# Eight float32 weights copied once to bf16 in DRAM, and the weight tiles read from the copies

## The chip, the cores and the metric

The kernel runs on the 8 cores of one Trainium2 chip, one program for all of them, each with its own inputs. The time is the device time of the slowest core in microseconds (us). The engines of a core are TensorE (PE in the profile; PEld its weight loads), VectorE (DVE), ScalarE (ACT), GpSimd (POOL) and SyncE (SP). POOL and SP issue DMAs here: POOL on queue q0, SP on queue q1, and both are carried by the same 16 DMA engines of the core. In this kernel the DMAs that change the type on the way, from float32 to bf16, are all POOL's.

## The reference, cut to what matters

One layer of an encoder for 4 prompts of 4096 frames and 16 running streams of 32 frames, model width 1024:

```
mk, mv = mem_prompt @ w_k, mem_prompt @ w_v            # 256 memory tokens
rq, rk, rv, rg, sq, sk, sv = split(x @ w_in)           # 1024 x 3584
ro  = retention(rope(rq), rope(rk), rv) ; norm, times silu(rg)
so  = stick_breaking_attention(sq, sk, sv)             # 8 heads of 64, causal
x = layer_norm(alpha * x + concat(ro, so) @ w_o)
x = layer_norm(alpha * x + softmax_attention(x @ w_q, mk, mv) @ w_om)
x = layer_norm(alpha * x + conv_ffn(x; w_up, w_dn))    # 1024 x 5632, width-3 conv, 2816 x 1024
```

All inputs, the weights among them, lie in DRAM as float32. The matrix products are made in bf16.

## The kernel before

Each core has half of one prompt (17 tiles of 128 frames, or 16 and a tile of zeros) and two of the running streams. The program writes down a list of operations in order; each engine runs its own operations in that order, and a wait on a semaphore stands before an operation whose input or buffer another engine or a DMA has to finish. So each queue, POOL's and SP's among them, is strictly in order, and an operation that waits holds all that is behind it on its engine. A POOL DMA also waits for the DMA 16 issues earlier, whose semaphore it takes over. A `fence` is a small VectorE memset that waits for all users of a shared scratch area (ARENA) before its next layout.

The stages are, in order: constants, among them CONVP and USTS_IN, gathers of single 4-byte elements on SP; the memory phase (mk and mv from w_k and w_v, stored by SP through one staging buffer); the history phase, three groups of five tiles, which needs only four of the seven column blocks of w_in; four main groups of 5, 4, 4 and 4 tiles; and a last main group for the two running streams. A main group reads w_in (7 tiles), w_o (2), w_q (2), w_om (2), w_up (12) and w_dn (6). At the end of the last prompt group SP scatters conv_o, at the end of the running streams conv_s, both element by element.

A weight tile is 128 partitions x 8 x 512 bf16, 1 MB, and there are four buffers WS that go round (`wload`, L342 to L346). Each tile is one DMA on POOL's queue, which reads float32 rows of 512 elements and writes bf16. A tile that is used by several groups is read and converted anew in each. In the history phase a group's XB loads (the frames as bf16) come first on POOL, L561; two buffers XB go round, so the third to fifth wait for TensorE's transposes behind the group's fence. The four w_in tiles follow. Their first user is L491.

Of the kernel before, what the change touches and what calls it, by code (L numbers as in the profile page):

```python
# [8 lines left out]
BF16 = mybir.dt.bfloat16  # L9
# [4 lines left out]
D = 1024  # L14
NH_TILES = 15
NO_TILES = 17
DFF = 2816
# [167 lines left out]
def build_program(stop_after=None):  # L185
# [11 lines left out]
    nc = bass.Bass("TRN2", target_bir_lowering=False, dynamic_dma_scratch_size=8192)  # L197
    P = Prog()
# [19 lines left out]
    w_in = din("w_in", [D, 3584])  # L218
    w_o = din("w_o", [D, D])
    w_q = din("w_q", [D, D])  # L220
    w_k = din("w_k", [D, D])
    w_v = din("w_v", [D, D])
    w_om = din("w_om", [D, D])
    w_up = din("w_up", [D, 2 * DFF])
    w_dn = din("w_dn", [DFF, D])
# [35 lines left out]
    ws_b = [Buf("ws%d" % i) for i in range(4)]  # L261
# [76 lines left out]
    def fence():  # L338
        j = SMALL[:, 60:61]
        P.add("dve", lambda e: e.memset(j, 0.0), reads=[], writes=[arena_b], extra=False)  # L340

    def wload(src_view, nk=8, ncols=512):  # L342
        i = ws_rot.next()
        dst = WS[i][:, 0:nk, 0:ncols]
        P.dma("pool", lambda e: e.dma_start(out=dst, in_=src_view), writes=[ws_b[i]], extra=False)
        return i  # L346

    def wview(w, cb, nk=8, k0=0, ncols=512):
        return w.rearrange("(kc p) n -> p kc n", p=128)[:, k0:k0 + nk, cb:cb + ncols]

    def transposes(e, bank, src, ntok, nblk, src_step=128):
        ins = None
# [8 lines left out]
    def to_xt(xb_i, t, ntok, col0):  # L361
        bk = tp_rot.next()
        src = XB[xb_i]
        P.pe(lambda e: transposes(e, bk, src, ntok, 8), reads=[xb_b[xb_i], c_b], writes=[ps_b[bk]])
        dst = XT[:, :, col0:col0 + ntok]
        srcp = PSB[:, bk, :].rearrange("p (a b) -> p a b", a=8)[:, :, 0:ntok]
        P.dve(lambda e: e.tensor_copy(out=dst, in_=srcp), reads=[ps_b[bk]], writes=[xt_b[t]])
# [49 lines left out]
    with nc.allow_non_contiguous_dma(reason="tiny per-partition conv parameter gather"):  # L417
        for r in range(4):
# [3 lines left out]
                  writes=[c_b], extra=False)  # L422
# [14 lines left out]
    def mem_phase_prompt():  # L437
        fence()
        AR.reset()
        MEMB = AR.take([128, 2, D], BF16)  # L440
        MEMT = AR.take([128, 8, 256], BF16)
        STG = AR.take([128, D], F32)
        memb_b, memt_b, stg_b = Buf("memb"), Buf("memt"), Buf("stg")
        P.dma("pool", lambda e: e.dma_start(out=MEMB, in_=memp.rearrange("(c p) n -> p c n", p=128)),
              writes=[memb_b])
        for mc in range(2):
            bk = tp_rot.next()
            src = MEMB[:, mc, :]
            P.pe(lambda e, src=src, bk=bk: transposes(e, bk, src, 128, 8), reads=[memb_b, c_b], writes=[ps_b[bk]])
            dst = MEMT[:, :, mc * 128:(mc + 1) * 128]  # L450
            srcp = PSB[:, bk, :].rearrange("p (a b) -> p a b", a=8)
            P.dve(lambda e, dst=dst, srcp=srcp: e.tensor_copy(out=dst, in_=srcp), reads=[ps_b[bk]], writes=[memt_b])
        for wi, (w, outd) in enumerate(((w_k, mk_o), (w_v, mv_o))):
            for cbk in range(2):
                si = wload(wview(w, cbk * 512))
                for mc in range(2):
                    bk = pj_rot.next()

                    def f(e, si=si, mc=mc, bk=bk):
                        ins = None  # L460
                        for kc in range(8):
                            ins = e.matmul(PS[:, bk, :], MEMT[:, kc, mc * 128:(mc + 1) * 128], WS[si][:, kc, :],
                                           start=(kc == 0), stop=(kc == 7))
                        return ins
                    P.pe(f, reads=[memt_b, ws_b[si]], writes=[ps_b[bk]])
                    sg_ = STG[:, cbk * 512:(cbk + 1) * 512]
                    P.act(lambda e, sg_=sg_, bk=bk: e.activation(out=sg_, in_=PS[:, bk, :], func=AF.Identity),
                          reads=[ps_b[bk]], writes=[stg_b])
                    dsto = outd[cbk * 2:cbk * 2 + 2, mc * 128:(mc + 1) * 128, :].rearrange("h p d -> p h d")
                    srco = sg_.rearrange("p (h d) -> p h d", h=2)  # L470
                    P.dma("sp", lambda e, dsto=dsto, srco=srco: e.dma_start(out=dsto, in_=srco), reads=[stg_b],
                          writes=[mko_b])
# [70 lines left out]
        P.dve(lambda e: e.tensor_copy(out=S16[:, :], in_=S[:, :]), reads=[s_b], writes=[s16_b])  # L543

    def history_phase():
        for g0 in range(0, NH_TILES, 5):
            tiles = list(range(g0, min(g0 + 5, NH_TILES)))
            fence()
            AR.reset()
            KBF = AR.take([128, 5, 512], BF16)  # L550
            VBF = AR.take([128, 5, 512], BF16)
            T1 = AR.take([128, 512], F32)
            T2 = AR.take([128, 512], F32)
            SKB = AR.take([128, 512], BF16)
            kbf_b = [Buf("kbf%d" % i) for i in range(5)]
            vbf_b = [Buf("vbf%d" % i) for i in range(5)]
            t12_b, skb_b = Buf("t12"), Buf("skb")
            ropei = {}
            for li, t in enumerate(tiles):
                i = xb_rot.next()  # L560
                P.dma("pool", lambda e, i=i, t=t: e.dma_start(out=XB[i][:, :], in_=xh[t * 128:(t + 1) * 128, :]),  # L561
                      writes=[xb_b[i]], extra=False)
                to_xt(i, li, 128, li * 128)
            for cbk in (1, 2, 5, 6):
                si = wload(wview(w_in, cbk * 512))
                for li, t in enumerate(tiles):
                    bk = proj_tok(si, li, 128, li * 128)
                    if cbk == 1:
                        ri = rope_rot.next()
                        P.dma("sp", lambda e, ri=ri, t=t: e.dma_start(out=ROPE[ri][:, :], in_=ropeh[t]),  # L570
                              writes=[rope_b[ri]], extra=False)
                        rope(bk, 128, ri, KBF[:, li, :], kbf_b[li], T1, T2, t12_b, True)
                    elif cbk == 2:
                        P.dve(lambda e, li=li, bk=bk: e.tensor_copy(out=VBF[:, li, :], in_=PS[:, bk, :]),
                              reads=[ps_b[bk]], writes=[vbf_b[li]])
                        ret_state_update(KBF[:, li, :], VBF[:, li, :], 128, [kbf_b[li], vbf_b[li]], GL128)
                    elif cbk == 5:
                        P.dve(lambda e, bk=bk: e.tensor_copy(out=SKB[:, :], in_=PS[:, bk, :]),
                              reads=[ps_b[bk]], writes=[skb_b])
                        tb = tp_rot.next()  # L580
                        P.pe(lambda e, tb=tb: transposes(e, tb, SKB, 128, 4), reads=[skb_b, c_b], writes=[ps_b[tb]])
                        dst = KT[:, :, t * 128:(t + 1) * 128]
                        srcp = PSB[:, tb, 0:512].rearrange("p (a b) -> p a b", a=4)
                        P.dve(lambda e, dst=dst, srcp=srcp: e.tensor_copy(out=dst, in_=srcp),
                              reads=[ps_b[tb]], writes=[kt_b[t]])
                    else:
                        P.dve(lambda e, t=t, bk=bk: e.tensor_copy(out=VS[:, t, :], in_=PS[:, bk, :]),
                              reads=[ps_b[bk]], writes=[vs_b[t]])
# [677 lines left out]
    with nc.allow_non_contiguous_dma(reason="feature-major conv state gather"):  # L1266
        for s in range(2):
            for r in range(2):
# [2 lines left out]
                                                            allow_slow_non_contiguous=True),  # L1271
                      writes=[usin_b], extra=False)

    mem_phase_prompt()
    if stop_after != "mem":
        history_phase()
        groups = [[0, 1, 2, 3, 4], [5, 6, 7, 8], [9, 10, 11, 12], [13, 14, 15, 16]]
        for gi, g in enumerate(groups):
            tiles = []
            for li, ti in enumerate(g):  # L1280
                tiles.append({"ntok": 128, "nreal": 128, "col0": li * 128, "kind": "p", "blk": NH_TILES + ti,
                              "otile": (ti - 1) if ti >= 1 else None,
                              "xsrc": xo[ti * 128:(ti + 1) * 128, :], "rope": ropeo[ti],
                              "last": ti == 16})
            main_group(gi, tiles)
            if stop_after in ("g0",) or (stop_after is not None and stop_after not in ("prompt",)):
                break
        if stop_after is None:
            tiles = [{"ntok": 128, "nreal": 32, "col0": s * 128, "kind": "s", "seq": s, "otile": None,
                      "xsrc": xs[s], "rope": ropes} for s in range(2)]  # L1290
            main_group(4, tiles)
# [106 lines left out]
```

How the kernel before makes its waits and increments, by code:

```python
            def body(e):  # L135
                waited = {}
                def wait(s, v):
                    k = id(s)
                    if waited.get(k, 0) >= v:
                        return
                    waited[k] = v
                    e.wait_ge(s, v)
                for op in mine:
                    for j in sorted(op.deps):
                        d = ops[j]
                        if d.is_dma:
                            wait(dsem[d.eng][d.slot], d.val)
                        else:
                            wait(sem[d.eng], d.seq)
                    if op.is_dma:
                        if op.prev_val > 0:
                            wait(dsem[op.eng][op.slot], op.prev_val)
                        ins = op.fn(e)
                        ins.then_inc(dsem[op.eng][op.slot], 16)
                    else:
                        ins = op.fn(e)
                        if op.signal:
                            ins.then_inc(sem[op.eng], 1)
                if ename in NDMA_SLOTS:
                    for s, v in enumerate(self.dma_slot_val[ename]):
                        if v > 0:
                            wait(dsem[ename][s], v)
```

## Time and profile before

| | |
|---|---|
| median of two runs | 5347.96 us (5344.57 to 5351.34) |
| profiled execution | 5348.52 us, its span 5346.8 us on core 3, the slowest |
| busy shares | PE 52%, PEld 22%, DVE 35%, ACT 42%, POOL 5% |
| queues, share of 16 DMA engines | q0 (POOL) 195.58 MB, 27.2%; q1 (SP) 52.51 MB, 5.8% |
| DRAM | 423.29 MB read, 20.32 MB written |
| chain of waits, by engine | PE 23%, issue 21%, DVE 19%, ACT 18%, DMA 13%, SPq 3% |

The span is the time from the first to the last instruction; the profiled execution's own time has 1.7 us more around it. The chain of waits goes back from the last instruction and counts at each step what released it. A busy share is a mean over stages with different limits. The byte counts of a queue are of bytes written, so a tile that is converted on the way counts with its bf16 size.

### The profile page before, as it was taken

What the parts mean: (1) busy time and instruction counts of PE and PEld (TensorE: products, weight loads), DVE (VectorE), ACT (ScalarE), POOL (GpSimd) and SP (SyncE); (2) the same over time, 40 slices, a digit from 0 to 9 for tenths busy, and PEclk for the clock granted to TensorE, in tenths of its full rate; (3) what the DMA queues carried; (4) which work ended last, traced back from release to release, by engine and by line L of the source; (5) the groups of instructions that cost most, each with busy time, mean ns of one, the idle gap of its engine ahead of it and who ended that gap; (6) DMA issues with size and microseconds to landing.
All of it is one profiled execution on the core that took longest, in us unless ns stands there. A gap on an engine that the chain in (4) does not pass through costs nothing.

```text
span 5346.8 us, 55709 instructions; the slowest of 8 cores (5274.9 to 5346.8 us)
## 1 busy us (share of the span) xinstructions
PE 2772.4 (52%) x12896; PEld 1181.4 (22%) x12896; DVE 1882.9 (35%) x4306; ACT 2248.3 (42%) x4997; POOL 243.1 (5%) x299
## 2 busy tenths in 40 slices
PE   1555555546744554564555546445555473353551
PEld 0222112223312111222211122121111221132330
DVE  0434222335543223463322236332223372321251
ACT  0000598503403993140299704106996040084430
POOL 0000000000000000000000000000000000202010
PEclk8877897567867997686799968779999686655575
DMA  6553100042451002265100044540000356806289
GB/s 71 84 86 59 23 1 1 9 63 48 72 106 32 1 1 47 45 98 106 32 1 1 9 63 71 103 75 10 1 1 9 63 73 68 97 2 64 41 100 48
DMA packets 399034, 251.64 MB, mean 47 GB/s; under 512 B 190144, under 2 KB 385984, under 8 KB 398720
## 3 DMA queue, kind: packets, MB, share of 16 engines
q0 software_dynamic: 259632, 195.58, 27.2%
q1 hardware_dynamic: 139088, 52.51, 5.8%
q8 instruction: 119, 1.95, 0.1%
q14 instruction: 195, 1.60, 0.1%
HBM read 423.29 MB, written 20.32 MB: 83 GB/s over the span
## 4 chain that ended last, share of the span: by engine, by line
PE 23%; issue 21%; DVE 19%; ACT 18%; DMA 13%; SPq 3%; ACTq 1%; DVEq 1%; POOL 0%; POOLq 0%
ACT ARENA L622 10%; PE PS L491 6%; ACT ARENA L640 4%; PE PS L1243 3%; DVE ARENA L1188 3%; DVE ARENA L1196 3%; PE PS L354 2%; PE PS L1119 2%; DMA WS<-w_in 2%; PE PS L633 2%; PE PS L999 2%; DMA WS<-w_dn 2%; SPq L1222 1%; DVE X L403 1%; DVE X L404 1%
## 5 line engine op out<-in xcount | busy, mean ns | idle before, releaser
L649 DVE TENSOR_TENSOR ARENA<-ARENA 128x512 bf16<-128x512 bf16 (+1 forms) x1144 | 410.0, 358 | 1316.8 <-PE PS L636 934.5
L633 PE MATMUL PS<-ARENA,NEGU 128*128 128x512 bf16 (+1 forms) x1256 | 426.5, 340 | 784.7 <-ACT ARENA L624 602.7
L624 ACT ACTIVATE ARENA<-ARENA,ONEC 128x512 bf16<-128x512 f32 (+1 forms) x1256 | 768.0, 611 | 119.5 <-ACT ARENA L622 4.1
L622 ACT ACTIVATE ARENA<-PS 128x512 f32<-128x512 f32 (+1 forms) x1256 | 604.9, 482 | 442.7 <-PE PS L618 422.0
L640 ACT ACTIVATE ARENA<-PS 128x512 bf16<-128x512 f32 (+1 forms) x1256 | 588.1, 468 | 3.5 <-PE PS L636 3.5
L491 PE MATMUL PS<-WS,XT 128*128 128x512 bf16 x1544 | 481.4, 475 | 112.8 <-DMA WS<-w_in 46.6
L1156 PE MATMUL PS<-XT,WS 128*128 128x512 bf16 (+2 forms) x2112 | 401.0, 341 | 113.3 <-ACT ARENA L1172 91.6
L615 PE MATMUL PS<-ARENA,KT 128*128 128x512 bf16 (+1 forms) x1240 | 443.0, 357 | 4.3 <-DVE ARENA L923 3.3
L657 PE MATMUL PS<-ARENA,VS 128*128 128x512 bf16 (+1 forms) x1240 | 440.9, 356 | 6.8 <-ACT ARENA L640 3.7
L636 PE MATMUL PS<-ARENA,NEGO 128*128 128x512 bf16 (+1 forms) x1200 | 427.7, 356 | 0.0
L354 PE MATMUL PS<-C,ARENA 128*128 128x128 bf16 x832 | 100.3, 278 | 591.3 <-DVE ARENA L1087 101.4
L633 PEld LDWEIGHTS PS<-ARENA,NEGU 128*128 128x128 bf16 x1256 | 123.4, 98 | 1261.0 <-issue 1261.0
L354 PE MATMUL PS<-C,XB 128*128 128x128 bf16 x576 | 69.3, 299 | 516.7 <-DVE XB L408 294.8
L1243 PE MATMUL PS<-WS,ARENA 128*128 128x512 bf16 x836 | 201.3, 407 | 211.6 <-DMA WS<-w_dn 173.9
L397 ACT ACTIVATE SMALL<-SMALL,EPSLN 128x1 f32<-128x1 f32 x57 | 16.8, 294 | 624.2 <-DVE SMALL L396 624.2
L380 DVE SCALAR_TENSOR_TENSOR X<-X,PS 128x512 f32<-128x512 f32 x114 | 78.4, 688 | 520.9 <-PE PS L1243 335.1
L1156 PEld LDWEIGHTS PS<-XT,WS 128*128 128x128 bf16 x2112 | 185.9, 99 | 327.8 <-issue 186.0
L491 PEld LDWEIGHTS PS<-WS,XT 128*128 128x128 bf16 x1544 | 172.8, 116 | 357.3 <-issue 266.7
L354 PEld LDWEIGHTS PS<-C,ARENA 128*128 128x128 bf16 x832 | 69.5, 123 | 667.3 <-issue 667.3
L1170 ACT ACTIVATE ARENA<-PS 128x512 f32<-128x512 f32 (+2 forms) x308 | 135.1, 439 | 173.8 <-PE PS L1156 66.2
L1172 ACT ACTIVATE ARENA<-PS,CONVP 128x512 f32<-128x512 f32 (+2 forms) x308 | 188.8, 618 | 0.0
L1077 ACT ACTIVATE ARENA<-PS,SMALL 128x256 f32<-128x256 f32 x76 | 35.0, 472 | 362.0 <-DVE SMALL L1070 362.0
(139 smaller groups left out, 3132.7 us busy)
## 6 DMA issues: line engine op xcount, KB each, us to landing
WS<-w_up POOLq DMA_DIRECT2D x50, 1024.0 KB, 10.8
WS<-w_in POOLq DMA_DIRECT2D x47, 1024.0 KB, 15.6
WS<-w_dn POOLq DMA_DIRECT2D x20, 1024.0 KB, 12.6
ARENA<-lnp SPq DMA_DIRECT2D x30, 512.0 KB, 5.0
WS<-w_o POOLq DMA_DIRECT2D x10, 1024.0 KB, 9.0
WS<-w_q POOLq DMA_DIRECT2D x10, 1024.0 KB, 16.8
WS<-w_om POOLq DMA_DIRECT2D x10, 1024.0 KB, 23.4
X<-xo SPq DMA_DIRECT2D x17, 512.0 KB, 7.6
```

The lines of the kernel that those rows point to most:

```text
L354: ins = e.transpose(PSB[:, bank, i * 128:i * 128 + ntok], src[0:ntok, i * src_step:i * src_step + 128], IDENT[0:ntok, 0:ntok])
L491: ins = e.matmul(PS[0:ntok, bk, :], XT[:, kc, col0:col0 + ntok], WS[si][:, kc, :], start=(kc == 0), stop=(kc == 7))
L615: ins = e.matmul(PS[0:nk, zb, 0:nq], ktap, qap, start=True, stop=(msk is None))
L622: P.chain("act", [lambda e: e.activation(out=EXPZ[xi][0:nk, 0:nq], in_=PS[0:nk, zb, 0:nq], func=AF.Exp, scale=0.125), lambda e: e.activati ...
L624: lambda e: e.activation(out=SP[xi][0:nk, 0:nq], in_=EXPZ[xi][0:nk, 0:nq], func=AF.Ln, bias=ONEC[0:nk, :], scale=1.0)],
L633: ins = e.matmul(PS[0:nk, zb, 0:nq], NEGU8[0:nk, 0:nk], SP[xi][0:nk, 0:nq], start=False, stop=first, skip_group_check=True)
L636: ins = e.matmul(PS[0:nk, zb, 0:nq], NEGO8[:, 0:nk], R[:, 0:nq], start=False, stop=True, skip_group_check=True)
L640: P.act(lambda e: e.activation(out=AT[xi][0:nk, 0:nq], in_=PS[0:nk, zb, 0:nq], func=AF.Exp, scale=0.125), reads=[ps_b[zb]], writes=[tmp["a ...
L649: fr.append(lambda e: e.tensor_tensor(out=R[0:nk, 0:nq], in0=R[0:nk, 0:nq], in1=SP[xi][0:nk, 0:nq], op=ALU.add))
L657: P.pe(lambda e: e.matmul(PS[:, ob, 0:nq], vap, AT[xi][0:nk, 0:nq], start=first, stop=last), reads=kb["bufs"] + [tmp["at_b"][xi]], writes= ...
L1156: ins = e.matmul(PS[:, pb[pi], 0:n], WS[si][:, kc, ci * 128:(ci + 1) * 128], XT[:, kc, c0:c0 + n], start=(kc == 0), stop=(kc == 7))
L1243: ins = e.matmul(PS[0:ntok, bk, :], HT[:, ch, col0:col0 + ntok], WS[sl[ch // 8]][:, ch % 8, :], start=(ch == 0), stop=(ch == NCH - 1))
```

## The change

Each weight gets an internal bf16 tensor in DRAM. `convert` copies it there with DMAs on POOL's queue from DRAM to DRAM, 512 rows of the weight in each. `wload` reads its tiles from these copies and waits for all conversion DMAs of that weight. The conversions are issued at five places: w_k and w_v ahead of the memory phase, w_in behind it, and in the three history groups, each time behind the XB loads and ahead of the w_in tiles: w_o, w_q and w_om in the first, w_up in the second, w_dn in the third.

```
--- before.py
+++ after.py
@@ -339,14 +339,38 @@
         j = SMALL[:, 60:61]
         P.add("dve", lambda e: e.memset(j, 0.0), reads=[], writes=[arena_b], extra=False)
 
+    WBF = {}
+    wconv_b = {}
+    WSPEC = {"w_k": (w_k, D, D), "w_v": (w_v, D, D), "w_in": (w_in, D, 3584), "w_o": (w_o, D, D),
+             "w_q": (w_q, D, D), "w_om": (w_om, D, D), "w_up": (w_up, D, 2 * DFF), "w_dn": (w_dn, DFF, D)}
+    for wname, (wap, rows, cols) in WSPEC.items():
+        sc = nc.dram_tensor(wname + "_bf", [rows, cols], BF16, kind="Internal").ap()
+        WBF[id(wap)] = (wname, sc)
+        wconv_b[wname] = []
+
+    def convert(names):
+        for wname in names:
+            wap, rows, cols = WSPEC[wname]
+            sc = WBF[id(wap)][1]
+            step = 512
+            for r0 in range(0, rows, step):
+                r1 = min(rows, r0 + step)
+                b = Buf("conv_%s_%d" % (wname, r0))
+                wconv_b[wname].append(b)
+                P.dma("pool", lambda e, sc=sc, wap=wap, r0=r0, r1=r1: e.dma_start(out=sc[r0:r1, :], in_=wap[r0:r1, :]),
+                      writes=[b], extra=False)
+
     def wload(src_view, nk=8, ncols=512):
+        view, wname = src_view
         i = ws_rot.next()
         dst = WS[i][:, 0:nk, 0:ncols]
-        P.dma("pool", lambda e: e.dma_start(out=dst, in_=src_view), writes=[ws_b[i]], extra=False)
+        P.dma("pool", lambda e: e.dma_start(out=dst, in_=view), reads=wconv_b[wname], writes=[ws_b[i]],
+              extra=False)
         return i
 
     def wview(w, cb, nk=8, k0=0, ncols=512):
-        return w.rearrange("(kc p) n -> p kc n", p=128)[:, k0:k0 + nk, cb:cb + ncols]
+        wname, sc = WBF[id(w)]
+        return (sc.rearrange("(kc p) n -> p kc n", p=128)[:, k0:k0 + nk, cb:cb + ncols], wname)
 
     def transposes(e, bank, src, ntok, nblk, src_step=128):
         ins = None
@@ -543,6 +567,7 @@
         P.dve(lambda e: e.tensor_copy(out=S16[:, :], in_=S[:, :]), reads=[s_b], writes=[s16_b])
 
     def history_phase():
+        later = {0: ["w_o", "w_q", "w_om"], 5: ["w_up"], 10: ["w_dn"]}
         for g0 in range(0, NH_TILES, 5):
             tiles = list(range(g0, min(g0 + 5, NH_TILES)))
             fence()
@@ -561,6 +586,7 @@
                 P.dma("pool", lambda e, i=i, t=t: e.dma_start(out=XB[i][:, :], in_=xh[t * 128:(t + 1) * 128, :]),
                       writes=[xb_b[i]], extra=False)
                 to_xt(i, li, 128, li * 128)
+            convert(later[g0])
             for cbk in (1, 2, 5, 6):
                 si = wload(wview(w_in, cbk * 512))
                 for li, t in enumerate(tiles):
@@ -1271,7 +1297,9 @@
                                                             allow_slow_non_contiguous=True),
                       writes=[usin_b], extra=False)
 
+    convert(["w_k", "w_v"])
     mem_phase_prompt()
+    convert(["w_in"])
     if stop_after != "mem":
         history_phase()
         groups = [[0, 1, 2, 3, 4], [5, 6, 7, 8], [9, 10, 11, 12], [13, 14, 15, 16]]
```

The order of POOL's queue, first at the start of the program, before the change (C is the constants, memp the memory tokens, xh the history frames):

```order
L414 DMA C<-cb 128x1536
L444 DMA ARENA<-memp 128x2x1024
L345 DMA WS<-w_k 128x8x512 x2
L345 DMA WS<-w_v 128x8x512 x2
L561 DMA XB<-xh 128x1024 x5
L345 DMA WS<-w_in 128x8x512 x4
```

And the same place after it:

```order
L438 DMA C<-cb 128x1536
L360 DMA w_k_bf<-w_k 32x16384 x2
L360 DMA w_v_bf<-w_v 32x16384 x2
L468 DMA ARENA<-memp 128x2x1024
L367 DMA WS<-w_k_bf 128x8x512 x2
L367 DMA WS<-w_v_bf 128x8x512 x2
L360 DMA w_in_bf<-w_in 112x16384 x2
L586 DMA XB<-xh 128x1024 x5
L360 DMA w_o_bf<-w_o 32x16384 x2
L360 DMA w_q_bf<-w_q 32x16384 x2
L360 DMA w_om_bf<-w_om 32x16384 x2
L367 DMA WS<-w_in_bf 128x8x512 x4
```

Four copies now stand ahead of memp, two between the memory phase and the first XB loads, and six between those and the w_in tiles. The second shape number is the length of a piece in elements.

POOL's queue in the second and third history group, before:

```order
L561 DMA XB<-xh 128x1024 x5
L345 DMA WS<-w_in 128x8x512 x4
L561 DMA XB<-xh 128x1024 x5
L345 DMA WS<-w_in 128x8x512 x4
L718 DMA XB<-xo 128x1024 x5
```

And after:

```order
L586 DMA XB<-xh 128x1024 x5
L360 DMA w_up_bf<-w_up 176x16384 x2
L367 DMA WS<-w_in_bf 128x8x512 x4
L586 DMA XB<-xh 128x1024 x5
L360 DMA w_dn_bf<-w_dn 32x16384 x5
L360 DMA w_dn_bf<-w_dn 16x16384
L367 DMA WS<-w_in_bf 128x8x512 x4
L744 DMA XB<-xo 128x1024 x5
```

The copies of w_up and of w_dn stand between the fifth XB load and the first w_in tile of their group. The instructions of the other engines and their order are the same before and after.

## Rows read from the trace of the kernel before

**Rows 1.** Who waited for whom: us in total, times, longest.
```profile
PE PS L1243 <- DMA WS<-w_dn: 173.9, 7, 52.8
PE PS L491 <- DMA WS<-w_in: 46.6, 8, 6.9
DVE EPSLN L423 <- DMA CONVP<-convp: 40.5, 1, 40.5
PE PS L1037 <- DMA WS<-w_q: 31.4, 4, 8.6
PE PS L1156 <- DMA WS<-w_up: 14.9, 2, 14.0
```

**Rows 2.** DMA queues, 140 to 150 us: packets, MB, share of 16 engines.
```profile
q0 software_dynamic: 1575, 1.60, 109.4%
```

**Rows 3.** DMA queues, 1097 to 1108 us.
```profile
q0 software_dynamic: 1063, 0.53, 38.6%
```

**Rows 4.** DMA queues, 97 to 118 us.
```profile
q1 hardware_dynamic: 1911, 1.85, 26.5%
```

**Rows 5.** Stretch 130 to 158, cores 2 and 3; last: PEclk, DMA share, GB/s.
```profile
130.00:158.00 28.00, 14.17 (x48) 5.02 (x48) 13.13 (x35) 0.00 (x0) 0.00 (x0) 0.78 1.11 169
...
130.00:158.00 28.00, 14.32 (x53) 5.48 (x54) 11.81 (x31) 0.00 (x0) 0.92 (x2) 0.71 1.13 164
```

**Rows 6.** DMA queues, 44 to 76 us.
```profile
q0 software_dynamic: 4004, 4.30, 100.0%
q1 hardware_dynamic: 5897, 0.02, 18.6%
```

**Rows 7.** Timeline of POOL: start, us, instruction, idle before and its releaser.
```profile
43.16 0.70 POOL L444 DMA_DIRECT2D ARENA<-memp  x1 [40.90 <-DVE SMALL L340]
```

**Rows 8.** Chain of waits in order of time: start us, us, what.
```profile
47.70 35.77 DMA USTS_IN<-scv
83.53 6.28 DMA USTS_IN<-scv
90.39 6.44 DMA mk_o<-ARENA
...
126.28 13.00 DMA WS<-w_in
...
211.41 12.52 DMA WS<-w_in
...
297.35 12.44 DMA WS<-w_in
```

**Rows 9.** Timeline of VectorE at the fence behind the memory phase.
```profile
118.62 0.06 DVE L340 MEMSET SMALL<- 128x1 f32 x1 [64.55 <-DMA mv_o<-ARENA]
```

**Rows 10.** Timeline of TensorE at w_dn (groups 0, 3, last) and w_up.
```profile
1412.70 25.38 PE L1243 MATMUL PS<-WS,ARENA 128*128 128x512 bf16 x110 [13.43 <-DVE ARENA L1215]
1451.55 26.42 PE L1243 MATMUL PS<-WS,ARENA 128*128 128x512 bf16 x110 [13.47 <-DMA WS<-w_dn]
...
4442.96 21.01 PE L1243 MATMUL PS<-WS,ARENA 128*128 128x512 bf16 x88 [30.34 <-DMA WS<-w_dn]
4481.47 20.54 PE L1243 MATMUL PS<-WS,ARENA 128*128 128x512 bf16 x88 [17.49 <-DMA WS<-w_dn]
...
5194.75 7.69 PE L1156 MATMUL PS<-XT,WS 128*128 128x256 bf16 x56 [14.00 <-DMA WS<-w_up]
...
5261.19 12.00 PE L1243 MATMUL PS<-WS,ARENA 128*128 128x512 bf16 x44 [52.84 <-DMA WS<-w_dn]
5306.93 11.32 PE L1243 MATMUL PS<-WS,ARENA 128*128 128x512 bf16 x44 [33.75 <-DMA WS<-w_dn]
```

**Rows 11.** The last stretch: SP's timeline, then q0 from 5216 to 5270 us.
```profile
5215.83 91.62 SPq L1222 DMA_DIRECT2D conv_s<-USTS  x4
...
q0 software_dynamic: 3124, 3.13, 92.0%
```

## The prediction

> **What bounds the kernel now.** I read the page's chain of waits first (its shares stand in the table above): no engine carries the span, the chain runs through TensorE, ScalarE and VectorE in turn, and DMA ends 13% of it. Only part of that is weights. The view of who waited for whom says which: TensorE waits 173.9 us for w_dn tiles, 46.6 for w_in, 31.4 for w_q, 14.9 for w_up [rows 1]. That is 267 us in all, and it caps what faster weight tiles can give back to TensorE. The attention stages, which hold most of the span, load no weights, so the change does not touch them.
>
> How fast does a weight tile come now? In a stretch with little but w_in tiles on the queue, q0 moved 1575 packets in 10 us [rows 2]. A tile is 1024 packets (128 partitions x 8 rows of 512), 64 on each of 16 DMA engines. 1575/16 = 98 packets per engine in 10 us is 102 ns each, so a tile takes 6.5 us once the stream runs. Each packet reads 2 KB (float32) and writes 1 KB (bf16); the profile counts the written bytes.
>
> **What a copied tile costs.** A packet from the copies reads 1 KB and writes 1 KB. Two rows bound it. Where q0 carried mostly mk_o and mv_o pieces (1 KB read, 512 B written), it was 38.6% busy on 16 engines for 11 us over 1063 packets: 64 ns each [rows 3]. Where q1 carried 1 KB stores, 1911 packets took 26.5% of 16 x 21 us: 47 ns [rows 4]. I take 64 ns, the row of the same queue: 4.1 us a tile instead of 6.5, a gain of 2.4 us. Not half: packets have a price besides their bytes.
>
> **What the conversion costs.** The eight weights are split into pieces of 16384 elements: 64 KB read, 32 KB written, DRAM to DRAM. By the order's shapes each of 16 engines gets 8 pieces for w_k and w_v, 14 for w_in, 12 for w_o, w_q and w_om, 22 for w_up, 11 for w_dn: 67 together. No row of the kernel before shows a DRAM-to-DRAM cast. From below: if the write is hidden, a piece is 32 times the 2 KB read of [rows 2], 32 x 102 ns = 3.26 us. From above: if the write comes on top at the price of [rows 4], 32 x 47 ns more, 4.75 us. Both rows are near; I take the middle, 4.0 us, since reads and writes of neighbouring pieces can overlap in part while all 16 engines share one memory. The pieces then cost 32, 56, 48, 88 and 44 us, 268 us of a full queue.
>
> All eight cores convert at the same time. In the w_in stretch core 2 wrote 169 and core 3 164 GB/s [rows 5], that is 330 GB/s read by each. The Trainium skill (HBM Reference, Specifications) gives two cores one stack of 716 GB/s, some 358 for each; the trace lies just under it. If writes count against that share as reads do, 16 pieces of 96 KB would take 4.4 us by that figure, and the sum below would come to about 5500 us, an estimate from that page.
>
> **What of it is on the path.** q0 is served in order, so whatever is issued behind a copy waits for it.
>
> Start: the first fence falls at 42.5 us (POOL issues memp at 43.16, released by VectorE) [rows 7], because VectorE waits 40.5 us for CONVP [rows 1], four 4-byte gathers on SP's q1. The copies of w_k and w_v now run in that time. Does q1 get through beside them? While weight tiles streamed, q1 got 5897 packets to q0's 4004 [rows 6], about 1.5 small packets per q0 packet; a gather of the same kind, USTS_IN, took 35.77 us there and 6.28 alone [rows 8]. Alternating by packet, a gather of 352 packets per engine gains almost nothing beside pieces of 4 us: q1 is held until they are through. I take the held case. The fence moves by 32 to 75 us. Then memp (16 packets of 4 KB an engine at twice 102 ns, 3.3 us) and four tiles at 4.1 us: 95. The w_in copy, 56 us: 151. The rest of USTS_IN, some 8 us: 159. The eight stores of mk_o and mv_o stand behind USTS_IN on SP; from the first (90.39) to the next fence (118.62) they take 28 us [rows 8, 9]: fence at 187 instead of 118.6, **+69 us**.
>
> History: before, w_in is issued 7.7 us after that fence and the first tile lands 13.0 us later (126.28 + 13.00) [rows 8]. Now a conversion is issued at this place, behind the group's fifth XB and ahead of w_in, and TensorE has nothing else to do. Group one: 48 + 6 (a tile and 2 us of latency) - 13.0 = **+41**. Group two (w_up): 88 + 6 - 12.5 = **+81.5**. Group three (w_dn): 44 + 6 - 12.4 = **+37.6** [rows 8]. POOL waits on semaphores for the copies, but in order the DMA queue would hold these tiles anyway; that adds nothing. The copies of w_up and w_dn are done hundreds of us before their first use.
>
> Sum of the losses: 69 + 41 + 81.5 + 37.6 = **229 us**.
>
> **What comes back later.** w_in, first tile of five main groups: 2.4 us each, 12 us (the mean wait, 46.6/8 = 5.8, leaves room). w_q, four groups: 10. The second half of w_dn in groups 0 to 2 waits for two tiles issued together (13.47 idle) [rows 10], 112 packets an engine, 38 ns less each: 4.3 x 3 = 13. In group 3 TensorE stands 30.34 us, then 17.49, because three w_dn tiles are late and meet the small scatter of conv_o [rows 10]. Quicker tiles land before the scatter begins; what is left is VectorE's 13.4 us (what group 0 waits there for its last HT) and 9 us: 25 back. In the last group w_up is bound by DMA, 14.0 us idle at 5194.75 [rows 10]. Its end is conv_s, four scatters that SP issues over 91.62 us, and w_dn waits of 52.84 and 33.75 us [rows 10, 11]. Beside conv_s, q0 managed 3124 packets in 54 us, 92.0% busy: 254 ns each instead of 102 [rows 11]. Four of the six w_dn tiles would now land before conv_s begins. Of those 50 us I take 29 back, as conv_s itself remains. So 14 + 29 = 43. Together 12 + 10 + 13 + 25 + 43 = **103 us**.
>
> **Sum.** 229 - 103 = +126 on the profiled 5348.5 us (0.6 above the median): **5475 us**, +2.4%. With pieces at 3.26 us the same steps give 52 + 32 + 65 + 29.5 - 103 = +75, 5424; at 4.75 us, 85 + 50 + 98 + 46 - 103 = +176, 5525. Some 2% (107 us, so 5455) is what this measurement can tell from no change; the forecast's own range lies on both sides of it.
>
> **Rivals.**
>
> *Small packets get through.* If a long piece is cut up, q1 goes on beside it. The fence then hardly moves (+3), the tiles land by 65, the w_in copy ends by 121 and is hidden by the stores up to about 122: +6 instead of +69. With the copies after the fences as above, 166 - 103 = +63, 5411 us; with 3.26 us pieces +27, 5375. It decides if a piece holds q1 for less than about 0.3 us. For it: pieces so long appear in no row. Against: the 1.5 to 1 of [rows 6]. The Trainium skill (DMA: Bandwidth & Descriptors, Queues, rings and completion order) says that the engines change queues at packet borders, and in its section SWDGE vs HWDGE vs iDMA that a packet is preferably at most 4096 B; by the second, this rival holds. No run here shows a longer one. Chance 0.25.
>
> *Slow copies.* Writes into DRAM disturb reads, as beside conv_s: 254/102 = 2.5 times the price, 8.1 us a piece. Then 159 + 90 + 172 + 83 - 103 = +401, 5750 us. Against: those were 4-byte writes, these are 32 KB. Chance 0.08.
>
> *The tiles get no faster*, a packet having a fixed price near 100 ns: the losses stay, the 103 us don't come: 5578 us. Against: 64 ns for a 1 KB read. Chance 0.07.
>
> *Faster.* If the pieces go faster than any read shown here, at 2.2 us, and q1 gets through, the copies cost 79 us after the fences; all of the 267 us of weight waits would have to go, for 5160 us. TensorE's place in the chain is taken at once by VectorE or conv_s, so I give it 0.05.
>
> That leaves 0.55 for the forecast, of which 0.37 lies above 5455 us. Slower by over 2%: 0.37 + 0.08 + 0.07 + 0.02 of the first rival = 0.54; within: 0.41; faster: 0.05. The range runs from the first rival's low end, 5375, to just below the third, 5570.
>
> **What would show it.** The first w_in matmul of the three history groups at some 249, 415 and 539 us (before 139, 224, 310), each with an idle of some 50, 90 and 45 us ended by DMA of w_in_bf; the fence at 75, not 43; TensorE's w_dn waits down to about 90 us; and a w_in tile of about 4 us in the stream. A fence near 45 us speaks for the first rival. The forecast is wrong if a piece takes less than 3 or more than 5 us, or if the later waits shrink by much more than a third.

## The result: 3.6% slower, with the losses where they were forecast

| | before | after |
|---|---|---|
| median of the runs compared | 5352.31 us (10 runs) | 5551.16 us (11 runs, 5541.64 to 5577.43) |
| ratio, 95% interval | | 1.0359 [1.0333, 1.0385] |
| profiled execution, span | 5348.52, 5346.8 | 5546.54, 5544.8 (core 3) |

From the page of the changed kernel: queue q0, DRAM traffic, the chain's shares by engine.

```profile
q0 software_dynamic: 130336, 230.71, 21.0%
...
HBM read 322.10 MB, written 55.45 MB: 68 GB/s over the span
...
PE 23%; issue 21%; DVE 19%; ACT 17%; DMA 11%; another core or an unknown queue 6%; SPq 3%; ACTq 1%; DVEq 1%; POOL 0%; POOLq 0%
```

By these totals the change looks good: 101 MB less is read, q0 is busy 21.0% of the span instead of 27.2%, DMA has 11% of the chain instead of 13%. The loss is in an entry that is new: "another core or an unknown queue". It is the time for which the chain waits behind copies or behind transfers that they hold back. The chain after, in order of time (start us, us, what), up to main group 0:

```profile
8.33 33.08 DMA CF<-cf
...
45.28 7.53 DMA CONVP<-convp
...
66.02 15.85 DMA USTS_IN<-scv
82.30 87.10 another core or an unknown queue
169.46 5.91 DMA USTS_IN<-scv
175.96 6.20 DMA mk_o<-ARENA
...
217.15 58.97 another core or an unknown queue
...
351.69 106.14 another core or an unknown queue
...
533.48 53.38 another core or an unknown queue
```

The last three pieces end at the first w_in matmul of the three history groups (276.26, 457.96 and 586.99 us; before 139.42, 224.07 and 309.93). The four pieces of this kind sum to 305.6 us, where [rows 8] had USTS_IN and three w_in tiles of 12 to 13 us. TensorE's first w_in matmuls of main group 0, before and after (start us, us, the instruction; last: idle before and its releaser):

```profile
397.06 3.57 PE L491 MATMUL PS<-WS,XT 128*128 128x512 bf16 x8 [6.76 <-DMA WS<-w_in]
```

```profile
665.28 3.23 PE L515 MATMUL PS<-WS,XT 128*128 128x512 bf16 x8 [3.04 <-DMA WS<-w_in_bf]
```

They come 268.2 us later than before. From there to the end the kernel is 70.2 us faster: 268.2 - 70.2 = 198 us, the difference of the spans.

Who waited for whom after (us in total, times, longest), against [rows 1]:

```profile
PE PS L515 <- DMA WS<-w_in_bf: 231.7, 8, 106.3
PE PS L1269 <- DMA WS<-w_dn_bf: 129.1, 7, 35.2
DVE SMALL L340 <- DMA mv_o<-ARENA: 115.7, 1, 115.7
...
DVE EPSLN L447 <- DMA CONVP<-convp: 74.8, 1, 74.8
...
PE PS L1182 <- DMA WS<-w_up_bf: 15.1, 2, 10.3
PE PS L1063 <- DMA WS<-w_q_bf: 14.4, 4, 5.2
```

Of the waits compared here, three grew: w_in from 46.6 to 231.7, CONVP from 40.5 to 74.8, and the fence's wait for mv_o, 64.55 in [rows 9]. The later gain shows at w_q (31.4 to 14.4) and w_dn (173.9 to 129.1), and w_up kept its wait.

### The profile page after: what moved, and what is told of

It is laid out like the page before. It is cut to its first block, busy times and chain, and to the rows that moved or that the text cites. A ratio compares the mean times of both kernels' runs of the same rounds, so it can differ in the third digit from the quotient of the medians.

```text
span 5544.8 us, 55749 instructions; the slowest of 8 cores (5482.3 to 5544.8 us)
## 1 busy us (share of the span) xinstructions
PE 2764.7 (50%) x12896; PEld 1184.7 (21%) x12896; DVE 1882.9 (34%) x4306; ACT 2245.0 (40%) x4997; POOL 255.1 (5%) x319
## 4 chain that ended last, share of the span: by engine, by line
PE 23%; issue 21%; DVE 19%; ACT 17%; DMA 11%; another core or an unknown queue 6%; SPq 3%; ACTq 1%; DVEq 1%; POOL 0%; POOLq 0%
ACT ARENA L648 9%; PE PS L515 6%; ACT ARENA L666 4%; PE PS L1269 3%; DVE ARENA L1214 2%; DVE ARENA L1222 2%; PE PS L378 2%; PE PS L1145 2%; PE PS L659 2%; PE PS L1025 2%; DMA WS<-w_dn_bf 1%; DVE X L427 1%; DVE X L428 1%; PE PS L1063 1%
## 5 line engine op out<-in xcount | busy, mean ns | idle before, releaser
L515 PE MATMUL PS<-WS,XT 128*128 128x512 bf16 x1544 | 476.1, 471 | 294.6 <-DMA WS<-w_in_bf 231.7
L1269 PE MATMUL PS<-WS,ARENA 128*128 128x512 bf16 x836 | 201.3, 406 | 167.0 <-DMA WS<-w_dn_bf 129.1
L404 DVE SCALAR_TENSOR_TENSOR X<-X,PS 128x512 f32<-128x512 f32 x114 | 78.4, 687 | 471.8 <-PE PS L1269 294.7
L781 ACT ACTIVATE ARENA<-PS 128x512 bf16<-128x512 f32 x19 | 11.1, 596 | 551.6 <-PE PS L515 551.4
L378 PEld LDWEIGHTS PS<-C,ARENA 128*128 128x128 bf16 x832 | 70.2, 124 | 692.8 <-issue 692.8
```

The lines of the kernel that those rows point to most:

```text
L378: ins = e.transpose(PSB[:, bank, i * 128:i * 128 + ntok], src[0:ntok, i * src_step:i * src_step + 128], IDENT[0:ntok, 0:ntok])
L515: ins = e.matmul(PS[0:ntok, bk, :], XT[:, kc, col0:col0 + ntok], WS[si][:, kc, :], start=(kc == 0), stop=(kc == 7))
L1269: ins = e.matmul(PS[0:ntok, bk, :], HT[:, ch, col0:col0 + ntok], WS[sl[ch // 8]][:, ch % 8, :], start=(ch == 0), stop=(ch == NCH - 1))
```

## The experiments

Ratios are to the kernel before, measured anew beside the runs in three rounds: 5355.75 us beside the four runs made first, 5350.73 beside the other four, 5352.31 beside the changed kernel, so that times of different rounds can be compared to some 5 us. The four runs made first: the copies moved under group 0's attention, the start's copies kept, the short pieces, and the contiguous stores on the changed kernel. Their *theory*: copies ahead of w_in add their own time; copies and small transfers on q1 alternate packet by packet, so long pieces hold q1; the later gain is smaller than forecast because the element-wise scatters of conv_o and conv_s slow the w_dn tiles. *Rivals*: the copies cost wherever they stand, as memory is shared by all; piece length is not what holds q1; the tiles are simply little faster.

### The copies moved under group 0's attention

```
-    convert(["w_k", "w_v"])                       # and convert(["w_in"]),
-            convert(later[g0])                    # in the history groups
+        src = sc if wconv_b[wname] else w          # in wview: w until copied
+        if gi == 0:                                # behind w_o's wloads
+            convert(["w_q", "w_om", "w_up", "w_dn", "w_in", "w_o"])
```

> The copies of w_q, w_om, w_up, w_dn, w_in and w_o are issued behind the w_o tiles of main group 0, so that they run under its attention, which moves no data; w_k and w_v, the history and the first w_in and w_o tiles read float32 as before. Theory (the loss is only the place of the copies, ahead of tiles that TensorE waits for; from the first main group on the copies give back 70 us, the difference of the two profiled spans behind the first w_in matmul of main group 0): first fence near 43 us, first w_in matmul of main group 0 near 397 us as before, 59 pieces of 4.4 us done some 260 us after they are issued, attention of group 0 not longer, total 5270 to 5300 us. Rival 1 (copies into DRAM disturb what runs beside them): attention of group 0 longer by over 10 us and the total above 5300. Rival 2 (the 70 us come from elsewhere, tiles from copies give nothing): 5340 to 5360.

Measured: 5543.07 us, 1.0332 [1.0284, 1.038]: the total was missed. The start is undisturbed again (fences at 42.37 and 117.64 us), but the kernel is as slow as the changed one. VectorE waits 246.3 us for v_o, 192.9 of it at once, and 114.4 us for k_o; before 67.7 and 36.3 in all. These 257 us more, less the later gain of 70, are the 187 us that it loses to the kernel before (5355.75 us beside it). SP's timeline of this kernel (start, us, instruction):

```profile
526.95 210.84 SPq L909 DMA_DIRECT2D v_o<-ARENA  x32
740.25 96.36 SPq L938 DMA_DIRECT2D k_o<-ARENA  x32
```

Before, the same 64 stores take 26.08 and 21.13 us (from 530.75 on). The queues of this kernel from 560 to 740 us (packets, MB, share of 16 engines):

```profile
q0 software_dynamic: 768, 19.92, 99.3%
q1 hardware_dynamic: 682, 0.15, 0.7%
```

The copies were issued at 536.94 us, while the stores still stood on SP. 19.92 MB are 608 pieces of 32 KB, beside 682 small packets on q1: about one small packet gets through for each piece of a copy, so the stores now take the copies' time. The expectation missed the total because the place was not free of q1's work; that the copies cost what is held behind them is what the start showed too.

### The start's copies kept, the other five moved

The same edit with `["w_o", "w_q", "w_om", "w_up", "w_dn"]`, the copies of w_k, w_v and w_in left where they were.

> Of the changed kernel the copies of w_k, w_v and w_in stay at the start, the other five go under the attention of main group 0 (w_o's first tiles read float32). Theory (losses add: 85 us at the start, 52, 97 and 43 in the three history groups): second fence near 204 us as in the changed kernel, the three history waits for w_in down to under 5 us, first w_in matmul of main group 0 near 455 us (before 397, changed 665), total 5330 to 5350. Rival (the history waits are not the copies' but a queue that is behind from the start on): some of the waits of 59, 106 and 53 us stay, total above 5400.

Measured: 5555.42 us, 1.0358 [1.0306, 1.041], a miss as the one above and for the same reason: VectorE waits 270.6 us for v_o, 214.5 at once. But the steps ahead of that place can be read. TensorE's first w_in matmuls of the history groups and of main group 0 (last: idle before, its releaser):

```profile
217.77 6.47 PE L516 MATMUL PS<-WS,XT 128*128 128x512 bf16 x23 [4.47 <-DMA WS<-w_in_bf]
295.63 6.75 PE L516 MATMUL PS<-WS,XT 128*128 128x512 bf16 x23 [4.40 <-DMA WS<-w_in_bf]
375.22 7.83 PE L516 MATMUL PS<-WS,XT 128*128 128x512 bf16 x23 [4.16 <-DMA WS<-w_in_bf]
454.75 3.19 PE L516 MATMUL PS<-WS,XT 128*128 128x512 bf16 x7 [5.08 <-DMA WS<-w_in_bf]
```

Without copies in front of them the three idles of 59.10, 106.27 and 53.51 us are 4.47, 4.40 and 4.16, and main group 0 starts 210.5 us earlier than after the change (454.75 against 665.28). Against the kernel before, the first of the four is 78.4 us late, which is the start; then each group makes good some 7 us (71.6, 65.3, 57.7), which I put down to its four faster w_in tiles; it was not taken apart. So the losses add as the prediction added them.

### The copies held until the stores are out

The first experiment's edit, and the copies wait for the buffer that attention's first transposes fill, which VectorE does behind the v_o and k_o stores:

```
+    def convert(names, after=()):
+                      reads=list(after), writes=[b], extra=False)
+            convert(["w_q", "w_om", "w_up", "w_dn", "w_in", "w_o"], sqt_b)
```

> As e1_hidden, but the copies also wait for the last tile of the query projection of main group 0, so that they start with its attention, when the v_o and k_o stores of the projection are through. Theory (in e1_hidden and e4_start_only the copies' whole gain went into v_o stores held on SP's queue; copies cost nothing where SP's queue has nothing that is waited for): VectorE's wait for v_o from 246 us back to some 65, w_in matmuls of main group 0 from 397 us, attention of group 0 of the same length, copies done some 260 us after their start near 595 us, total 5270 to 5300. Rival 1 (copies slow TensorE or ScalarE in attention as well, by the memory or the clock): group 0's attention over 10 us longer, total above 5310. Rival 2 (bf16 tiles give nothing back): 5340 to 5360.

Measured: 5281.59 us, 0.9853 [0.9804, 0.9903], as expected: the gain is under 2%, but its interval lies wholly below 1. SP's timeline of this kernel, then its queue q0 from 596 to 840 us:

```profile
534.76 26.72 SPq L909 DMA_DIRECT2D v_o<-ARENA  x32
563.88 21.02 SPq L938 DMA_DIRECT2D k_o<-ARENA  x32
```

```profile
q0 software_dynamic: 1013, 26.38, 97.8%
```

The stores take 26.72 and 21.02 us again. The copies are issued from 599.87 on and fill q0 until about 880 us, and no compute engine of this core waits for a DMA in that time. From main group 0's first w_in matmul to its first w_o matmul, with the attention between them, the median of the eight cores is 628 us, before 626. This settles the first rival: the copies cost nothing where no DMA is waited for. The 71 us below the kernel before (5281.59 - 5352.31; 69 against the 5350.73 measured beside it) are the later gain by itself, 70.2 in the changed kernel.

### Short pieces

```
-            for r0 in range(0, rows, step):        # 512 rows, whole width
+            for r0 in range(0, rows, 1024):
+                for c0 in range(0, cols, 512):     # 512 columns: 2 KB read, 1 KB written
```

> The changed kernel with the copies made in column blocks of 512, so that a piece is 2 KB read and 1 KB written instead of 64 and 32 KB; places and bytes are the same. Theory (long pieces hold SP's small transfers, the price goes by bytes): CF, 33 us in the changed kernel, lands in under 5 us; CONVP still shares the queue for the first copies, so the first fence falls from 77 to some 65-70 us; USTS_IN gets 1.5 packets through for each piece, so the second fence falls from 204 to 170-185; the history groups' waits of 59, 106 and 53 us stay within 10%; total 5515 to 5535. Rival 1 (piece length does not matter for the small queue, only the time until the copies are done): CF stays at some 30 us, the fences at 77 and 204, total 5545 to 5560. Rival 2 (a piece has a price of its own besides its bytes): history waits longer by over 20%, total above 5580.

Measured: 5570.23 us (median of three runs), 1.0394 [1.0341, 1.0446]; VectorE's fences at 76.08 and 205.76 us. They did not move, so this part of the theory falls, and the total was missed. The queues of this kernel from 100 to 140 us:

```profile
q0 software_dynamic: 4100, 4.14, 93.5%
q1 hardware_dynamic: 4097, 0.02, 13.6%
```

The two queues do alternate, one packet for one. 4097/16 = 256 small packets per engine in 40 us are 156 ns for each pair. So a gather of 352 packets per engine takes some 55 us beside 1 KB pieces, and before it took 35.77 us beside cast tiles [rows 8], which is 352 x 102 ns, the price of the packets that it alternated with. What passes during the copy is not enough to matter, whatever the piece's length. Only a transfer of few packets gains: CF took 12.81 us here. From 360 to 440 us q0 wrote 108 GB/s, with long pieces 114 from 355 to 450: to some 5%, a copy is priced by its bytes. The waits of the first and the third history group grew all the same, 59.10 to 68.18 us and 53.51 to 61.03, more than the tenth expected; why is open.

### Contiguous stores of conv_o and conv_s

```
-  out=conv_o[r, :].rearrange("(c p) -> p c", p=128), in_=USTATE[:, :, r]
+  out=conv_o[r, :].rearrange("(p c) -> p c", p=128), in_=USTATE[:, r, :]   # conv_s likewise
```

> The changed kernel, but conv_o and conv_s are written in contiguous runs of 44 elements for each partition instead of element by element (their elements land in another order than the reference's). Theory (the later gain fell short, 70 instead of 103 us, since 4-byte scatters, the core's own and its neighbour's on the same memory, hold up the w_dn and w_up tiles of the last two groups): waits of TensorE for w_dn_bf fall from 129 to 60-80 us on the slowest core, the 15 us for w_up_bf vanish, the last fence no longer waits for conv_s, total 5440 to 5480. Rival 1 (these waits are the tiles' own transfer time): w_dn waits above 110, total above 5520. Rival 2 (only the core's own queue counts): the wait for w_up_bf, during which this core has no scatter, stays near 15 us.

Measured, on the changed kernel: 5467.70 us, 1.02 [1.0149, 1.025], 83 us less than with the scatters (5551.16). The waits of this kernel for w_dn:

```profile
PE PS L1269 <- DMA WS<-w_dn_bf: 47.5, 5, 10.5
```

The wait falls from 129.1 to 47.5 us, the wait for w_up is gone, 15.1 us more; together, 97 us, that covers the 83. So much of these waits was the scatters', not the tiles' own transfer.

> The kernel before, with conv_o and conv_s written in contiguous runs of 44 elements (another order of their elements than the reference's); weights are read as float32. Theory (the 4-byte scatters cost the kernel before about as much as the changed one, and most of the w_dn wait of 173.9 us is theirs): w_dn waits 60 to 90 us on the slowest core, w_up waits under 5, total 5255 to 5285; against e2_flat behind the first w_in matmul of main group 0, bf16 tiles are then worth 60 to 80 us without any scatter. Rival (float32 tiles are late by their own length): w_dn waits above 110, total above 5300.

The same edit in the kernel before: 5253.76 us, 0.9804 [0.9755, 0.9854]; w_dn waits 81.3 us instead of 173.9. The scatters cost the kernel before some 97 us (5350.73 measured beside it), more than the 71 us that the copies give where they cost nothing. From main group 0's first w_in matmul to the end, this kernel takes 4857 us (394.7 to 5251.4) and the one with copies 4782 (667.3 to 5449.4): without the scatters bf16 tiles are worth 75 us.

### Contiguous reads of CONVP and USTS_IN

```
-  in_=convp[r, :].rearrange("(c p) -> p c", p=128)
+  in_=convp[r, :].rearrange("(p c) -> p c", p=128)     # scv and USTS_IN likewise
```

> The changed kernel with the constants CONVP and USTS_IN read in contiguous runs of 44 elements for each partition (their elements end up in another order, so the convolution's values differ from the reference): 8 small packets on each DMA engine for each of the eight gathers instead of 352. Theory (SP's queue and the copies share the DMA engines packet by packet, so the start is lost to the number of small packets that come late, 2816 on each engine): the first fence falls from 77 to 45-50 us, USTS_IN is through before the w_in copy begins, the second fence falls from 204 to 140-160, total 5490 to 5515. Rival (SP's queue gets nothing until the copies are done, however few its packets): the first fence near 50, the second above 180, total above 5520.

Measured, on the changed kernel: 5511.50 us, 1.0292 [1.023, 1.0353]. VectorE's fences, then SP's timeline of this kernel:

```profile
54.36 0.06 DVE L340 MEMSET SMALL<- 128x1 f32 x1
165.48 0.06 DVE L340 MEMSET SMALL<- 128x1 f32 x1 [99.80 <-DMA mv_o<-ARENA]
```

```profile
73.60 77.85 SPq L495 DMA_DIRECT2D mk_o<-ARENA  x4
```

The fences came 22 and 38 us earlier, both a little later than expected. The first is still late because CF, which the edit leaves alone, is held as in the changed kernel (SP goes on behind it at 42.19 us), the second because the stores of mk_o take 77.85 us beside the w_in copy, 13.81 before the change: stores on q1 are held as the gathers were.

### Both gains together

The copies held as above, and conv_o and conv_s turned on TensorE (a float32 transpose into PSUM), so that they are stored in rows of 128 elements:

```
+  ins = e.transpose(PS[0:44, 7, k*128:(k+1)*128], src, IDF[:, :])
+  P.dve(lambda e: e.tensor_copy(out=SA[0:44, 0:npt], in_=PS[0:44, 7, 0:npt]), ...)
+  P.dma("sp", ... out=dsto.rearrange("(c p) -> c p", p=128), in_=SA[0:44, k*128:(k+1)*128])
```

> e5_hidden_late with conv_o and conv_s transposed on TensorE (6 transposes of 128x44, one copy by VectorE) and stored in runs of 128 elements, all outputs as in the reference. Theory (gains of the two add: 65 to 70 us from tiles out of the copies, some 80 from the scatters): 5180 to 5220, faster than both kernels by over 2%. Rival (the two gains are the same waits, counted twice): 5250 to 5280.

Measured: 5187.83 us, 0.9678 [0.9623, 0.9733], the fastest kernel of the study. Its waits for w_dn:

```profile
PE PS L1276 <- DMA WS<-w_dn_bf: 46.6, 5, 9.4
```

71 us from the first gain and 94 more from this one: they add.

## Why the prediction was right, and where its terms were off

The direction and the mechanism held: copies ahead of the w_in tiles are exposed, q1's transfers are held at the start, and bf16 tiles return less than that later. The total lies 76 us above the forecast and inside the range. Of these 76, 39 are losses that were larger and 33 a later gain that was smaller; the other 4 lie between the profiled executions and the medians. Term by term:

| term | forecast | measured |
|---|---|---|
| a piece | 4.0 | 4.64 |
| first fence | 75 | 76.82 |
| second fence, against before | +69 | +85 |
| history groups | +41, +81.5, +37.6 | +52, +97, +43 |
| w_in of main group 0 | (with the later gain) | -9 |
| losses, to main group 0 | 229 | 268 |
| later gain | 103 | 70 |

**The price of a piece.** This is the term of the losses that was mis-sized. The DMA traffic after the change from 355 to 450 us, within the copy of w_up:

```profile
DMA packets 346, 10.81 MB, mean 114 GB/s; under 512 B 16, under 2 KB 16, under 8 KB 16
...
q0 software_dynamic: 346, 10.81, 100.8%
```

16 of the 346 packets are tiny; the other 330 hold 32 KB written each: one piece, one packet. 100.8% of 16 engines in 95 us are 4.64 us for each of them, and the row of the first experiment gives 4.7 (99.3% of 16 x 180 us over 608). I took 4.0 between 3.26 and 4.75. With 4.64 my steps give 82, 49, 96 and 45 us, 271 in place of 229; measured are 85, 52, 97 and 43, 277, less the 9 at main group 0. The Trainium skill's share per core (HBM Reference, Specifications) gave 4.4 if writes count as reads do, an estimate; the row lies some 5% above it. The Trainium skill's preference for packets of at most 4096 B (DMA: Bandwidth & Descriptors, SWDGE vs HWDGE vs iDMA), which the first rival leaned on, does not hold for these copies.

**The start.** The first fence's time was right by luck in part, by a row that I had not named. Not CONVP but the small load of CF ahead of it was held: 33.08 us instead of 1.61, while the gathers of CONVP ran at their old speed once w_k and w_v were copied (7.53 us each at first, 7.80 before). The queues from 8 to 41 us after the change:

```profile
q0 software_dynamic: 159, 3.64, 96.9%
q1 hardware_dynamic: 143, 0.00, 0.4%
```

About one small packet passes per piece. CF has 8 packets on each engine, and the copies of w_k and w_v happen to have 8 pieces on each, so that it lands when they do. Through the w_in copy, from 100 to 160 us, it is 223 packets on each queue. The Trainium skill (DMA: Bandwidth & Descriptors, Queues, rings and completion order) says that each DMA engine takes its queues in turn and drains a whole packet before it changes; these counts agree. So "small packets get through" fell. Its condition was wrong as well: with pieces of 0.15 us, half of its 0.3, the fence stayed where it was. Of the 17 us by which the second fence came later than forecast (203.70 against 187), the 14 pieces of w_in at 4.64 are 9 and the first fence 2; the rest was not taken apart.

**The history groups.** With 4.64 us a piece my steps give 49, 96 and 45 us, 189 in place of 160; the groups lost 52, 97 and 43, 192. Against the run with the copies moved out of the groups, the first matmuls come 58.5, 103.8 and 49.4 us further behind, where 12, 22 and 11 pieces are 55.7, 102.1 and 51.0. So a group loses its copy's own time to within 3 us, and a fence 2.8 us later explains that of the first group.

**The later gain.** It came in other places than forecast. TensorE reaches its first wait of group 3 for w_dn 211.5 us later than before (4659.28 - 35.20 against 4442.96 - 30.34), and SP issues conv_s 217.1 us later (5432.89 against 5215.83 [rows 11]); the span ends 198 us later. SP's line after the change, and the gain by stretches:

```profile
5432.89 72.78 SPq L1248 DMA_DIRECT2D conv_s<-USTS  x4
```

| stretch | forecast gain | measured |
|---|---|---|
| main group 0 to group 3's first wait for w_dn | 33 | 57 |
| from there to conv_s, with group 3's w_dn and w_up | 41 | -6 |
| conv_s to the end | 29 | 19 |

In the first stretch the tiles gave more than forecast: the waits for w_q shrank by 17 us (10 forecast), w_in's piece of the chain in main groups 0 to 3 by 18 (10), w_dn in groups 0 to 2 by 10 (13); the other 12 us were not taken apart. A tile's speed was underrated. The DMA traffic of a stretch of w_up tiles after the change, from 4395 to 4420 us on core 3:

```profile
DMA packets 1375, 5.26 MB, mean 210 GB/s; under 512 B 91, under 2 KB 91, under 8 KB 1375
...
q0 software_dynamic: 1375, 5.26, 63.3%
```

That is 184 ns a packet on average. 91 of them are tiny; the other 1284 hold 4 KB each, four rows of 1 KB, at 197 ns. A tile is 16 of these on each engine, 3.15 us instead of the 4.1 taken from [rows 3].

What failed are the terms beside the scatters: group 3 (25 forecast) and w_up (14), and in part the last group. TensorE at these places after the change, against [rows 10]:

```profile
4659.28 21.98 PE L1269 MATMUL PS<-WS,ARENA 128*128 128x512 bf16 x88 [35.20 <-DMA WS<-w_dn_bf]
4699.73 20.55 PE L1269 MATMUL PS<-WS,ARENA 128*128 128x512 bf16 x88 [18.46 <-DMA WS<-w_dn_bf]
...
5424.82 5.11 PE L1182 MATMUL PS<-XT,WS 128*128 128x256 bf16 x24 [10.26 <-DMA WS<-w_up_bf]
5454.18 11.00 PE L1269 MATMUL PS<-WS,ARENA 128*128 128x512 bf16 x44 [24.25 <-DMA WS<-w_dn_bf]
5486.78 11.76 PE L1269 MATMUL PS<-WS,ARENA 128*128 128x512 bf16 x44 [21.60 <-DMA WS<-w_dn_bf]
```

Group 3's idles grew, 30.34 to 35.20 and 17.49 to 18.46. The step that failed reads "Quicker tiles land before the scatter begins". POOL issued the four w_dn tiles from 4612.73 to 4624.74, before core 3's own scatter, which SP issues at 4634.82, but beside that of core 2, its neighbour, at 4613.17 (each core's time counts from its own first instruction). SP of core 2:

```profile
4613.17 10.51 SPq L1254 DMA_DIRECT2D conv_o<-USTATE  x2
```

The queues of core 3 from 4625 to 4655 us, then those of core 2 in the same stretch:

```profile
q0 software_dynamic: 451, 1.75, 89.5%
...
q1 hardware_dynamic: 7, 0.00, 0.0%
```

```profile
q1 hardware_dynamic: 6184, 0.02, 122.6%
```

Core 3's tile packets take 952 ns instead of 184 while its own q1 carries 7 packets and core 2's carries 6184. In the last group it is the same from 5396 to 5425 us: 346 packets of core 3 at 1088 ns, none on its own q1, 8142 on core 2's.

It was so in the kernel before too, where [rows 10] was read as a meeting with core 3's own scatter. Its queues from 4400 to 4422 us, then core 2's, then core 3's SP:

```profile
q0 software_dynamic: 665, 0.68, 77.7%
```

```profile
q1 hardware_dynamic: 6880, 0.03, 146.7%
```

```profile
4423.36 27.15 SPq L1228 DMA_DIRECT2D conv_o<-USTATE  x2
```

The casting tiles take 411 ns a packet, where [rows 2] reckoned the same way (109.4% of 16 x 10 us over 1575) give 111, before core 3 has issued a scatter at all. Its w_up tiles met core 2's conv_s as well, from 5166 to 5194 us, at 171 ns, and the stretch of [rows 11] too: from 5214 to 5246 us core 2's q1 carried 11728 packets, core 3's 541. I had read the w_up stretch as "bound by DMA" and never opened the other core.

Not every other core's scatter does this. After the change, from 4616 to 4624 us, cores 0, 2 and 6 scatter (2397, 2179 and 2867 packets on q1), and core 4 still reads at 173 ns a packet. Once core 4 scatters, from 4626 to 4650 us with 9141 packets, the packets of core 5 take 708 ns. The Trainium skill (DMA: Bandwidth & Descriptors, Specifications) has a transfer of under 512 B done as read-modify-write; that no run here takes apart, but these are 4 B each.

In the last group the waits for w_dn did shrink, by 41 us, more than the 29 forecast: 52.84 and 33.75 became 24.25 and 21.60. But the kernel ends with conv_s, not with w_dn. VectorE's last fence, before and after:

```profile
5328.48 0.06 DVE L340 MEMSET SMALL<- 128x1 f32 x1 [9.44 <-DMA conv_s<-USTS]
```

```profile
5525.86 0.06 DVE L340 MEMSET SMALL<- 128x1 f32 x1 [26.52 <-DMA conv_s<-USTS]
```

The time saved at w_dn is waited out there, 26.52 us instead of 9.44. What is left of the gain is that conv_s itself, from its issue to this fence, takes 93 us instead of 113.

That the scatters are the cause is shown by the contiguous stores (82 us of waits gone). How it divides between a core's own and its neighbour's rests on the traces alone: the experiment took both away at once.

## What to carry to other kernels

In these runs a bulk copy costs its own time to whatever is issued behind it on its queue, and holds each small packet of the other queue for one packet of its own; put it where neither its queue nor any small transfer is waited for, and check both. A DMA that is late for no reason on its own core may be late because of the neighbour's: open the queues of the other core of its pair in the same stretch. Before counting a wait as a gain, see what ends last behind it. Total bytes and shares of busy time said the opposite of the truth here.

## What the runs showed that I had not expected

- Plain bf16 rows of 1 KB go out four to a packet, 4 KB in 197 ns, while the cast from float32 keeps 1 KB written per packet (102 ns): 3.15 against 6.5 us a tile.
- A neighbour's 4-byte scatter makes plain reads five times slower (184 to 952 ns a packet) and casting ones nearly four times (111 to 411 ns); element-wise conv_o and conv_s cost 83 to 97 us.
- Left open: whether 4.64 us a piece is the limit of the shared memory or of each engine's reads and writes (one core copying alone was not tried); and how much of the scatters' cost is a core's own and how much its neighbour's.
